# Reordering the last stage of a two-block kernel: projection adds first, sums and spread of the first half earlier, residual adds split anew between GpSimd and VectorE

## The edit

TensorE takes the three open square sums of the first half behind the first projection tile of the second half, and the spread behind the second tile. VectorE adds projection tiles before the gains that stand beside them, and no longer adds the residual between gains. GpSimd adds the residual of tiles 0 to 12, and VectorE that of tiles 13 to 15 behind all its gains; SyncE waits accordingly. ScalarE calls a square root on a one-column tile ahead of the squares.

```diff
+LAST_ON_POOL = KT + 5
...
+        warm = fixed("warm", [P, 1])
...
@@ SyncE
                 for k in range(KT):
                     n = e * KT + k
-                    sp.wait_ge(post_h[n % 2].sem, post_h[n % 2].at(1, n // 2))
+                    done, turn = (post_h[1], n) if n < LAST_ON_POOL else (post_h[0], n - LAST_ON_POOL)
+                    sp.wait_ge(done.sem, done.at(1, turn))
                     sp.dma_start(out[:, k, half_of(e)], resid[:, k, half_of(e)]).then_inc(store.sem, 16)
...
@@ GpSimd
-            residual(1)
+            pool.wait_ge(refill.sem, refill.at(1))
+            residual(1, range(LAST_ON_POOL))
...
@@ TensorE
             def last_second(d):
-                if d < 3:
-                    square_part(5, 0, 5 + d)
+                if d == 0:
+                    for k in range(5, KT):
+                        square_part(5, 0, k)
+                if d == 1:
+                    spread_rstd(5, 0)
                 if d >= 3:
                     square_part(5, 1, d - 3)
-                if d == 5:
-                    spread_rstd(5, 0)
...
@@ ScalarE
+            act.activation(warm[:], eps[:], ACT.Sqrt)
             act.wait_ge(e_yl.sem, e_yl.at(SG_TILES - 1))
             act.dma_start(resid[:], res_scr).then_inc(refill.sem, 16)
...
@@ VectorE
             for t in range(2 * KT):
                 last_add(0, t)
-            for t in range(2 * KT, 2 * KT + 4):
-                last_add(1, t)
+            def last_gain(n):
+                gain(5, acc, n % KT, n // KT, "l1_post_g", post_t)
+
+            last_add(1, 2 * KT)
             reciprocal(5, 0)
+            last_add(1, 2 * KT + 1)
             for i in range(4):
-                layer_output(5, 1, 0, 2 * i, "l1_post_g")
-                last_add(1, 2 * KT + 4 + i, N_IN - 1 if i == 3 else None)
+                last_add(1, 2 * KT + 2 + i)
+                last_gain(2 * i)
+                last_gain(2 * i + 1)
+            last_add(1, 3 * KT - 2)
+            last_add(1, 3 * KT - 1, N_IN - 1)
             reciprocal(5, 1)
-            for k in range(0, KT, 2):
-                layer_output(5, 1, 1, k, "l1_post_g")
+            for n in range(KT, 2 * KT):
+                last_gain(n)
+            dve.wait_ge(refill.sem, refill.at(1))
+            for n in range(LAST_ON_POOL, 2 * KT):
+                dve.wait_ge(post_t.sem, post_t.at(1, n))
+                tile = resid[:, n % KT, half_of(1)]
+                dve.tensor_tensor(tile, tile, acc[:, n % KT, half_of(1)], ALU.add).then_inc(post_h[0].sem, 1)
```

## What the kernel has to compute

```python
def rmsnorm(x, g):
    xf = x.astype(jnp.float32)
    y = xf * lax.rsqrt(jnp.mean(xf * xf, axis=-1, keepdims=True) + EPS)
    return (y * g.astype(jnp.float32)).astype(x.dtype)

def odd_mixer(h, sg_norm_g, w_in, w_spatial, b_spatial, w_out):
    ...
    y = u * vs.reshape(B, S, SG_WIDTH) * jax.nn.silu(z)
    return jnp.einsum('bse,ed->bsd', y, w_out)

def second_block(x, ...):
    ...
        hn = rmsnorm(h, pre_g)
        ...
        h = h + rmsnorm(y, post_g)
    return h
```

## The kernel as it stood

| what | value |
|---|---|
| median of 3 runs | 3134.0 us (3133.04 to 3135.56) |
| profiled execution: own time, span | 3136.14 us, 3134.4 us |
| PE busy | 2935.7 us, 94% |
| DVE busy | 1498.8 us, 48% |
| POOL busy | 1200.4 us, 38% |
| ACT busy | 794.3 us, 25% |
| refill of `resid` from its scratch copy, 4096 KB | 12.9 us from issue to landing |

### One profiled run, no edit

How to read it: one execution, slowest core, us unless ns; L and a number is a source line. 1 busy time by engine, 2 the same in 40 slices (tenths; PEclk the granted TensorE clock), 3 DMA queues, 4 the chain that set the end, 5 groups by cost and what they waited for, 6 DMA issues and landing times.

```text
span 3134.4 us, 38375 instructions
## 1 busy us (share of the span) xinstructions
PE 2935.7 (94%) x14298; PEld 2324.2 (74%) x14298; DVE 1498.8 (48%) x2235; ACT 794.3 (25%) x1396; POOL 1200.4 (38%) x560
## 2 busy tenths in 40 slices
PE   5899999999979999999997998998879999999997
PEld 2578888888757777777766787877758878888885
DVE  6433433433454556666555655747350134444444
ACT  3410000000053333333332223232233332211212
POOL 0254444444422422122211233334244356565554
PEclk8999999999989999999998999988889999999998
DMA  8111111111111010010100121111222221111112
GB/s 363 61 54 50 50 47 47 47 47 47 41 68 41 22 34 27 27 33 27 33 20 14 41 61 32 48 40 54 81 81 100 81 74 61 60 54 66 54 61 114
DMA packets 58221, 185.24 MB, mean 59 GB/s; under 512 B 17300, under 2 KB 17428, under 8 KB 55976
## 3 DMA queue, kind: packets, MB, share of 16 engines
q1 hardware_dynamic: 37152, 152.68, 14.3%
q10 hardware_dynamic: 21000, 31.61, 2.9%
HBM read 163.22 MB, written 21.05 MB: 59 GB/s over the span
## 4 chain that ended last, share of the span: by engine, by line
PE 81%; DVE 10%; ACT 3%; issue 3%; POOL 1%; DMA 1%; DVEq 0%; POOLq 0%; ACTq 0%; SPq 0%
PE ps L597 26%; PE ps L599 25%; PE ps L598 25%; PE ps L720 1%; PE ps L923 1%; PE ps L665 1%; DVE tree L1746 1%; DVE acc L1864 1%; DVE da_sq L2027 1%; PE ps L771 1%; PE ps L683 1%; DVE ml_t L2133 1%; PE ps L914 1%; DMA edge<-edges 1%; ACT sg_g L1696 0%
## 5 line engine op out<-in xcount | busy, mean ns | idle before, releaser
L458 POOL TENSOR_TENSOR slab_hi<-slab_raw,zero 128x1024 fp32r<-128x1024 f32 x227 | 445.3, 1962 | 1557.7 <-PE ps L599 1466.0
L597 PE MATMUL ps<-h_hi,slab_hi 128*128 128x512 f32 x2512 | 1003.7, 400 | 21.9 <-DVE h_lo L1827 15.5
L598 PE MATMUL ps<-h_lo,slab_hi 128*128 128x512 f32 x2512 | 989.6, 394 | 0.0
L599 PE MATMUL ps<-h_hi,slab_lo 128*128 128x512 f32 x2512 | 989.1, 394 | 0.0
L460 POOL TENSOR_TENSOR slab_lo<-slab_raw,slab_hi 128x1024 fp32r<-128x1024 f32 x227 | 573.0, 2524 | 17.8
L597 PEld LDWEIGHTS ps<-h_hi,slab_hi 128*128 128x128 f32 x2512 | 479.6, 191 | 124.5 <-issue 12.9
L599 PEld LDWEIGHTS ps<-h_hi,slab_lo 128*128 128x128 f32 x2512 | 478.2, 190 | 103.8
L598 PEld LDWEIGHTS ps<-h_lo,slab_hi 128*128 128x128 f32 x2512 | 479.3, 191 | 96.0 <-issue 0.2
L1864 DVE TENSOR_TENSOR acc<-ps,acc 128x512 f32<-128x512 f32 x448 | 295.0, 688 | 55.2 <-PE ps L599 53.3
L1871 DVE TENSOR_TENSOR ffn_p<-ps,ffn_g 128x1024 f32<-128x1024 f32 x22 | 26.9, 1225 | 457.0 <-PE ps L599 449.8
L1862 DVE SCALAR_TENSOR_TENSOR resid<-ps,mod,resid 128x512 f32<-128x512 f32 x320 | 212.5, 744 | 0.0
(11 more groups left out here) (296 smaller groups left out, 4043.0 us busy)
## 6 DMA issues: line engine op xcount, KB each, us to landing
slab_raw<-w_in SPq DMA_DIRECT2D x168, 512.0 KB, 3.5
mod_big<-mod_w SPq DMA_DIRECT2D x12, 2048.0 KB, 13.1
slab_raw<-w_c SPq DMA_DIRECT2D x43, 512.0 KB, 3.5
res_scr<-resid ACTq DMA_DIRECT2D x4, 2048.0 KB, 7.4
resid<-res_scr ACTq DMA_DIRECT2D x2, 4096.0 KB, 12.9
gv_scr<-sg_t ACTq DMA_DIRECT2D x16, 512.0 KB, 2.6
slab_raw<-gv_scr SPq DMA_DIRECT2D x16, 512.0 KB, 3.5
resid<-x_t SPq DMA_DIRECT2D x2, 2048.0 KB, 16.6
```

The source lines that it names most:

```text
L458: pool.tensor_tensor(hi, raw[slot][:], zeros, ALU.add).then_inc(hi_done.sem, 1)
L597: pe.matmul(dst, w_h, r_h, start=first, stop=False, skip_group_check=True)
L598: pe.matmul(dst, w_h, r_l, start=False, stop=False, skip_group_check=True)
L599: return pe.matmul(dst, w_l, r_h, start=False, stop=last, skip_group_check=True)
```

## On the chip

The edit hardly moved the run time (-0.41%).

| kernel | median | ratio to before, 95% interval |
|---|---|---|
| before | 3133.98 us (8 runs) | |
| changed | 3120.62 us (8 runs, 3119.78 to 3125.28) | 0.9959 (0.995 to 0.9968) |

The change saves 13.4 us, 0.41%. The profiled execution took 3120.12 us, its span is 3118.4 us.

The account below looks back on a forecast made before the run. The prediction took VectorE to set the old end and GpSimd's adds and stores the new one: 6.2 us sooner less 1.5 us saves 4.7, ending near 3129.7 in place of 3134.4. It predicted 3129.2 us, range 3126.2 to 3132.4.

Parts of the forecast that it names:

- The work of TensorE stays the same: TensorE's work is unchanged in amount; only the first half's spread moves, behind the second tile, near 3099.5 instead of 3106.73.
- 6.2 us sooner: Last stage, VectorE: last projection add near 3111.3, right behind TensorE; second half's first gain near 3116.9, 6.2 us sooner.
- GpSimd's queue and bunched stores: Program end: GpSimd's thirteen in-order adds until about 3125, then four stores needing about 4.8 us, cost 1.5 of 6.2 us.
- the assumed 5.65: Last stage: 5.65 us from last projection add to second half's first gain, through square, sum, root, reciprocal and spread.
- Thirteen adds on GpSimd at 1.64 us: Last stage, GpSimd: thirteen residual adds instead of eight, in order, 1.64 us each, from 3103.5 to about 3125.
- the half of 2.39 us: GpSimd's residual adds: running at half of 2.39 us while VectorE idles would save some more than 4.7 us.

## Looking back

### Why the prediction missed the size

**The main cause of the measured outcome is two gains, of which the forecast knew one.** The larger is the reordered end. The changed kernel with its early square root written into an existing column, so that no tile moved in SBUF, took 3126.73 us against 3134.89 of the kernel before (ratio 0.9972, 0.9959 to 0.9986): 8.2 us by the medians, and 7.0 us in the trace of the last stage. The other 5 to 6 us come from a side effect: one tile of one column, declared for the early square root, moves `resid` and the whole work area by 32 bytes. The kernel before with only 32 unused bytes in that place, and not an instruction changed, took 3129.06 us in place of 3134.89 (ratio 0.9985, 0.9976 to 0.9995). That the shift brings this gain is shown; how it does so is shown in part.

**"The work of TensorE stays the same": this step failed.** By it everything ahead of the last stage stood at nothing in the forecast. The instructions are the same, but their time is not, and the traces show two differences.

The first is the pace of matmuls, at a clock granted in full. The mean matmul on the low part of the feed-forward operand took 389 ns in the changed kernel and in the kernel before with 32 bytes put in, and 395 ns in the kernel before, in the kernel before with 64 bytes put in, and in the change without any tile moved. The feed-forward stage went from 686.4 us to 682.1 in the changed kernel, and to 683.1 with the 32 bytes alone. The attention and mLSTM stage lost 2.6 us (1504.2 to 1506.8); there the matmul on the mLSTM operand went from 400 to 406 ns.

The second is the clock. The two kernels with unmoved tiles had 3.4 us at half clock (0.50 to 0.51) at the start of the gate values, into which ten matmuls fell and not the sixteen of the next 3.4 us, and 3.4 us more in the gating stage; the four traces with moved tiles have neither. The stage of the gate values went from 193.5 to 191.9 us by this, and so, by an estimate from that 1.6 us, did as much of the gating stage's 3.7 us (525.0 to 521.3). Whether the shift keeps the clock up or chance did is open. So is the cause of the other 2 us of the gating: they were gone in a kernel with the same layout and the old split of the residual adds (523.3 us).

Together the four stages are 7.0 us shorter. The remaining 2.0 us of the 16.0 us between the two spans lie ahead of the feed-forward stage, whose start was between 156.4 and 158.9 us in all kernels without following either part of the change; the profiled execution of before was 2 us over its median, too.

**The reordered end: the mechanism was right on VectorE's queue, three terms were off, and the last path was another.** The forecast was that VectorE's projection adds no longer stand behind gains and residual adds, so that the last add follows TensorE at once, 6.2 us sooner, and that 1.5 us of it go to GpSimd's queue and bunched stores, which leaves 4.7. Counted from the last gate, the last add came 6.7 us sooner (37.5 to 30.8 us): nearly as forecast. From that add to the first gain of the second half it took 4.72 us, not the assumed 5.65, mainly since the spread took 1.37 us in place of 2.08: it began 3.8 us after the last projection matmul, at a mean granted clock of 0.81, where before it began 10.2 us after that matmul and ran at 0.50 (1.2 GHz), as these windows show (the clock in the column of its own, DMA share and GB/s behind it), before first, then changed:

```profile
3121.00:3123.10 2.10, 2.08 (x8) 1.78 (x8) 0.00 (x0) 0.00 (x0) 0.00 (x0) 0.50 0.00 0
```
```profile
3105.00:3106.40 1.40, 1.33 (x8) 1.08 (x8) 0.01 (x1) 0.00 (x0) 0.00 (x0) 0.81 0.47 176
```

And from the first gain to the end it took 11.9 us instead of 11.3, a loss of 0.6 us, not 1.5. Together 6.7, 0.9 and -0.6 are 7.0 us.

The 1.5 us stood for a path that did not come to be: GpSimd adding last, near 3125, with the stores of the last tiles bunched behind it and 4.8 us from there to the end. Counted from the last gate, the engines' last add ended 0.9 us ahead of that; it was VectorE's (3115.06), and from there to the end (3118.4) it took 3.3 us.

**"Thirteen adds on GpSimd at 1.64 us": this term was mis-sized.** The 1.64 us in the kernel before was the time of an add that met a residual add of VectorE, which reads two SBUF operands. The change removes just those from the stretch. Beside gains and projection adds, which read one operand from PSUM, GpSimd took 1.25 us (eight in 9.98 us), near the half of 2.39 us that the forecast had named as a chance. Of the last five, four took about 1.27 us, and the one that met VectorE's residual adds took 1.71. With the old split put back it took 1.60 to 1.66 us again, and the last stage 48.3 us instead of 47.4. The Trainium skill, "SBUF — State Buffer", section "SBUF: two separate sides", states that VectorE and GpSimd share a pair of ports that one instruction holds for its whole length, and that a VectorE instruction with two SBUF inputs takes part in this when GpSimd's reads SBUF. The trace agrees: with the old split, a VectorE add of 0.68 us began 0.22 us ahead of GpSimd's, and that one took 0.35 us longer than 1.25. VectorE pays as well: of its three last residual adds, the two that met GpSimd's took 1.04 and 1.75 us, and the third, with GpSimd done, 0.68. So the end of the span was set by VectorE's last add and its store, and not by GpSimd, which was done at 3113.9.

**The early spread** cost TensorE no wait: it began at 3089.96, 0.28 us after the start of the matmul ahead of it. No kernel was run with the spread alone in its old place, or without the early square root, so their shares of the 6.1 us that the order gives without the new split are not separated from that of the adds.

### What to carry to other kernels

A change that declares a tile, however small, also moves every tile behind it: compare the addresses of the matmul operands before and after, and time the kernel with the tile alone, before the gain is put down to the order of the work. Compare the two traces stage by stage from common marks. Where a stage that the diff does not touch differs, look at its granted clock first, and then at a run with only the padding; here the two still leave about 4 of the 9.0 us open. And read an instruction's duration together with what ran beside it: if the change removes the neighbour, the old duration is not the price any more.

### What the runs showed of the hardware that was not expected

The place of tiles in SBUF changes the pace of TensorE, with the clock granted in full (1.00 from 300 to 840 us). With the work area 32 bytes past a multiple of 64, the matmuls of 128x512 on the feed-forward operands took 397, 395 and 395 ns (two kernels); on a multiple of 64 they took 396, 392 and 389 (three kernels). Moved by 64 bytes they took 395, 398 and 395, and the feed-forward stage 687.1 us (686.4 before, 682.1 to 683.1 with 32 bytes). The rule is not settled. The mLSTM matmul on the low part took 397 ns before and 402 with 64 bytes put in, though it lies on a multiple of 64 in both. And the gating matmuls differed between two kernels of one layout (393 and 391 ns, or 395 and 395), so something other than the layout also counts there. Which operand makes the difference, the matmul's own or that of another engine working beside it, was not separated, since all tiles of the work area moved together; that the matmuls on `h_hi` and `h_lo`, which did not move, changed by 1 ns at most speaks for the matmul's own.
